# First expert's inputs from a selection product, and the state-space output product ordered by weight slot

### What is the reference?

```python
def hier_moe(xn, w_rg, w_re, w_g, w_u, w_d):
    ...
        lg = (t @ w_rg).astype(F32)
        gi = jnp.argmax(lg, axis=-1)
        ...
        top_p, top_i = lax.top_k(pe, MOE_TOPK)
        ...
        h = jax.nn.silu(jnp.einsum('nd,edf->nef', t, w_g)) * jnp.einsum('nd,edf->nef', t, w_u)
        h = h * gate[..., None].astype(h.dtype)
        return jnp.einsum('nef,efd->nd', h, w_d)
def odd_mixer(...):
    ...
    return yz.reshape(bsz, t, D_INNER).astype(xn.dtype) @ w_out, new_buf, s_fin
def reference(...):
    for layer in range(DEPTH):
        ...                       # layer 0: even_mixer, layer 1: odd_mixer
        hp = hp + yp
        hs = hs + ys
        ...
        hp = hp + ffn(rmsnorm(hp, norm_ffn[layer]))
        hs = hs + ffn(rmsnorm(hs, norm_ffn[layer]))
```

### What does the change do?

Expert 0's inputs no longer come from the table: a product of `ones` and `earlier` writes the row numbers 0 to 127 across bank 2, VectorE compares them with every token's place in expert 0 and so makes a zero-one matrix `picked`, and TensorE multiplies the token rows with it (`pick_x`: 24 products). Expert 1's rows and all later ones are scattered and read as before. The state-space output product now goes through the slots one by one, with all eight banks as accumulators, and the first expert weights of layer 1 are issued slot by slot as the slots come free; sums and logits of layer 1 move to banks 0 and 1 and to the last slot's pass.

```diff
@@ route_pe
             mm.then_inc(sem("routed"), 1)
+            pe.matmul(bank[2][:, 0:P], ones[:, :], earlier[:, :], start=True, stop=True)
             for i in range(4):
                 piece(i)
@@ route_dve
+            step(dve.tensor_scalar(rem, place[:, :, 0:1], -1.0, None, ALU.add))
+            for t in range(3):
+                own(dve.tensor_scalar(picked[:, t, 0:CAP[l]], bank[2][:, 0:CAP[l]], rem[:, t, :], None, ALU.is_equal))
             step(dve.tensor_copy(counts, bank[1][:, 48:64]))
@@ few_pe
+            def pick_x():
+                for half in range(2):
+                    for c in range(4):
+                        at = P * (4 * half + c)
+                        for t, n in TILES:
+                            mm = pe.matmul(bank[half][:, cap * c:cap * c + cap], xn_tok[0:n, t, at:at + P], picked[0:n, t, 0:cap],
+                                           start=(t == 0), stop=(t == 2))
+                    mm.then_inc(sem("xs_turned"), 1)
...
             pe.wait_ge(sem("moved_taken"), MOVES * l + 6)
-            turn_x(0, 0)
+            pick_x()
@@ few_act
+            act.sem_inc(sem("x0_rows"), 16)
+            take_x(0)
             act.wait_ge(sem("rows_moved"), 144 * l + 96)
-            load_x(0)
             load_x(1)
-            take_x(0)
             load_x(2)
@@ odd_out_pe
-            for c0 in (0, 4):
-                for s in (0, 2, 3, 1):
-                    slot_loaded(pe, s, 18 if s == 3 else 19)
-                    for c in range(c0, c0 + 4):
...
+            for i, s in enumerate((0, 2, 3, 1)):
+                slot_loaded(pe, s, 18 if s == 3 else 19)
+                for c in range(KC):
+                    if i == 0 and c == 4:
                         pe.wait_ge(sem("tails_taken"), 8)
+                    for k in range(4):
+                        mm = pe.matmul(bank[c][:, 0:NT], slot_f[s][:, k, P * c:P * c + P], y_cat[:, 4 * s + k, :],
+                                       start=(i == 0 and k == 0), stop=(i == 3 and k == 3))
+                    if i == 3:
+                        mm.then_inc(sem("odd_out"), 1)
+                        if c == 2:
+                            pe.wait_ge(sem("h_ready"), H_BEFORE[3] + 2)
+                        if c >= 2:
+                            route_part_pe(pe, 1, c - 2)
+                if i < 3:
+                    mm.then_inc(sem("odd_out"), 1)
+            route_part_pe(pe, 1, KC - 2)
             route_part_pe(pe, 1, KC - 1)
@@ sync engine
-            sp.wait_ge(sem("odd_out"), KC)
-            for e in range(2):
-                for q in range(3):
-                    expert_piece(sp, 1, e, e, q)
+            for n, e, q in ((1, 0, 0), (2, 0, 2), (3, 1, 0), (3 + KC, 0, 1)):
+                sp.wait_ge(sem("odd_out"), n)
+                expert_piece(sp, 1, e, e, q)
+            for q in (1, 2):
+                expert_piece(sp, 1, 1, 1, q)
```

More of the change, by code:

```diff
@@ L271, in route_rows_act @@
             act.wait_ge(sem("norm_sum"), k)
-            own.step_to(act.copy(route_rows[32:33, 0:NT], bank[7][32:33, 0:NT]), sem("norm_root"), k + 1)
+            own.step_to(act.copy(route_rows[32:33, 0:NT], bank[SUMS_BANK[k]][32:33, 0:NT]), sem("norm_root"), k + 1)
         def route_setup_dve(dve, own):
@@ L278, in route_setup_dve @@
                 own(dve.memset(order[:, :, i:i + 1], float(8 >> i)))
+        SUMS_BANK, LOGITS_BANK = {1: 7, 2: 7, 3: 0}, (6, 1)
         def route_part_pe(pe, l, c):
@@ L284, in route_part_pe @@
             pe.wait_ge(sem("xn_ready"), XN_BEFORE[1 + 2 * l] + c + 1)
-            mm = pe.matmul(bank[6][0:20, 0:NT], wr[:, l, c, :], xnT[:, c, 0:NT], start=(c == 0), stop=(c == KC - 1))
+            mm = pe.matmul(bank[LOGITS_BANK[l]][0:20, 0:NT], wr[:, l, c, :], xnT[:, c, 0:NT], start=(c == 0), stop=(c == KC - 1))
             if c == KC - 1:
@@ L293, in norm_part_pe @@
             for j in range(c.start, c.stop):
-                mm = pe.matmul(bank[7][:, cols], ones[:, :], sq[:, j, cols], start=(j == 0), stop=(j == KC - 1))
+                mm = pe.matmul(bank[SUMS_BANK[k]][:, cols], ones[:, :], sq[:, j, cols], start=(j == 0), stop=(j == KC - 1))
             if i == len(NORM_PARTS[k]) - 1:
@@ L1190, in build @@
         route_rows = part(8000, NTP)[0:33, :]
+        picked = part(9400, 3, 96)
         ROUTE_STEPS = 9
@@ L1307, in route_dve @@
             dve.wait_ge(sem("routed"), 3 * l + 1)
-            own.step_to(dve.tensor_copy(route_rows[0:20, 0:NT], bank[6][0:20, 0:NT]), sem("route_step"), route_step(l, ROWS))
+            own.step_to(dve.tensor_copy(route_rows[0:20, 0:NT], bank[LOGITS_BANK[l]][0:20, 0:NT]), sem("route_step"), route_step(l, ROWS))
             dve.wait_ge(sem("routed"), 3 * l + 2)
@@ L2420, in odd_out_pe @@
                 mm.then_inc(sem("tails_turned"), 1)
-            for c0 in (0, 4):
-                for s in (0, 2, 3, 1):
-                    slot_loaded(pe, s, 18 if s == 3 else 19)
-                    for c in range(c0, c0 + 4):
[L2425 to L2434, removed]
-                        pe.wait_ge(sem("tails_taken"), 8)
-                        for i in range(4):
-                            route_part_pe(pe, 1, i)
+            for i, s in enumerate((0, 2, 3, 1)):
+                slot_loaded(pe, s, 18 if s == 3 else 19)
+                for c in range(KC):
+                    if i == 0 and c == 4:
+                        pe.wait_ge(sem("tails_taken"), 8)
+                    for k in range(4):
[10 more added lines that the diff above has]
+            route_part_pe(pe, 1, KC - 2)
             route_part_pe(pe, 1, KC - 1)
@@ L2450, in odd_out_dve @@
             for c in range(KC):
-                dve.wait_ge(sem("odd_out"), c + 1)
-                own.step_to(dve.tensor_tensor(hT[:, c, :], hT[:, c, :], bank[c % 4][:, 0:NT], ALU.add), sem("h_ready"), H_BEFORE[3] + c + 1)
+                dve.wait_ge(sem("odd_out"), 3 + c + 1)
+                own.step_to(dve.tensor_tensor(hT[:, c, :], hT[:, c, :], bank[c][:, 0:NT], ALU.add), sem("h_ready"), H_BEFORE[3] + c + 1)
                 gained(dve, own, 1, c)
```

### What did one profiled run look like?

One profiled execution on the slowest core, in us unless ns is written; L12 is line 12 of the kernel. 1 busy time (PEld: TensorE's weight loads), 2 busy tenths in 40 slices (PEclk: granted clock), 3 DMA queues, 4 the chain that ended last, 5 costly groups with the idle time before them and its releaser, 6 DMA issues. The chain is left out here.

```text
span 1654.5 us, 33201 instructions
## 1 busy us (share of the span) xinstructions
PE 1397.8 (84%) x13741; PEld 917.3 (55%) x13741; DVE 612.2 (37%) x1458; ACT 368.3 (22%) x956; POOL 111.2 (7%) x187
## 2 busy tenths in 40 slices
PE   5999878878889486777839999999889479999995
PEld 3434546546556354454526666666566246666674
DVE  3325157676511210011124787778810301111112
ACT  1011234545420200000012344433210111110011
POOL 0001102332210100000020000000000100000001
PEclk9999967787889699889969999999889779999997
DMA  9367348897870699999992355555330779999983
GB/s 312 142 238 261 122 130 271 277 331 265 310 248 2 240 383 388 396 394 388 354 270 66 106 159 170 174 165 157 123 98 0 283 251 397 394 382 385 392 313 116
DMA packets 198630, 407.73 MB, mean 246 GB/s; under 512 B 14632, under 2 KB 101401, under 8 KB 198425
## 3 DMA queue, kind: packets, MB, share of 16 engines
q1 hardware_dynamic: 163760, 333.21, 55.8%
q0 software_dynamic: 14880, 48.98, 8.9%
q10 hardware_dynamic: 19836, 23.36, 4.8%
HBM read 363.86 MB, written 41.64 MB: 245 GB/s over the span
## 5 line engine op out<-in xcount | busy, mean ns | idle before, releaser
L1498 PE MATMUL four<-ring,arena 128*32 128x256 f32 x4096 | 259.4, 409 | 70.3 <-issue 68.7
L1498 PEld LDWEIGHTS four<-ring,arena 128*32 128x32 f32 x4096 | 165.0, 118 | 156.3 <-issue 105.1
L2029 PE MATMUL four<-xnT,ring 128*128 128x320 f32 x768 | 215.9, 435 | 0.0
L2029 PEld LDWEIGHTS four<-xnT,ring 128*128 128x128 f32 x768 | 142.5, 190 | 62.0 <-issue 8.0
L1518 PE MATMUL bank<-ring,arena 128*32 128x256 f32 x2560 | 144.8, 380 | 5.1 <-issue 2.7
L1621 DVE TENSOR_TENSOR arena<-arena,four 128x128 f32<-128x128 f32 x64 | 18.5, 289 | 321.6 <-ACT arena L1564 321.6
L1518 PEld LDWEIGHTS bank<-ring,arena 128*32 128x32 f32 x2560 | 96.5, 110 | 43.4 <-issue 9.6
L1564 ACT ACTIVATE arena<-four 128x128 f32<-128x128 f32 x64 | 17.8, 278 | 335.6 <-PE four L1498 335.6
L797 DVE STREAM_TRANSPOSE ring<-ring 128x1024 f32<-128x1024 f32 x64 | 76.3, 1225 | 37.4 <-PE four L897 15.4
L839 POOL DMA_DIRECT2D ring<-in_cache_v x128 | 69.0, 539 | 221.5 <-issue 195.1
L374 PE MATMUL four<-ring,xnT 128*128 128x512 f32 x160 | 72.9, 612 | 0.0
(11 more groups left out here) (413 smaller groups left out, 1873.0 us busy)
## 6 DMA issues: line engine op xcount, KB each, us to landing
ring<-in_w_expert_down SPq DMA_DIRECT2D x32, 2048.0 KB, 13.0
ring<-in_w_expert_gate SPq DMA_DIRECT2D x32, 2048.0 KB, 13.8
ring<-in_w_expert_up SPq DMA_DIRECT2D x32, 2048.0 KB, 19.1
ring<-in_cache_k SPq DMA_DIRECT2D x128, 256.0 KB, 4.5
ring<-in_cache_v POOLq DMA_DIRECT2D x128, 256.0 KB, 5.9
ring<-in_w_in_even SPq DMA_DIRECT2D x9, 2048.0 KB, 15.7
ring<-in_w_in_odd SPq DMA_DIRECT2D x16, 1024.0 KB, 10.0
ring<-in_w_in_odd SPq DMA_DIRECT2D x16, 512.0 KB, 10.8
```

Source lines behind the costliest of these rows:

```text
L1498: mm = pe.matmul(bank[2 + s][pair_rows(p), 0:256].rearrange("p (q n) -> p q n", q=2), x_in[par][:, k, 32 * s:32 * s + 32], w[:, :, k, P * ...
L2029: mm = pe.matmul(bank[c % 3][:, 0:NT], w[:, k, P * (c % 4):P * (c % 4) + P], xnT[:, k, 0:NT], start=(k == 0), stop=(k == KC - 1))
```

### How fast was the old version?

| what | value |
|---|---|
| time, median of three runs | 1663.73 us |
| profiled execution: its own time, and its span | 1656.64 us, 1654.5 us |
| busy share of TensorE, VectorE, ScalarE | 84%, 37%, 22% |
| TensorE idle until rows of the table have arrived (`turn_x`, L1484) | 44.4 us in two waits |
| state-space output product (L2428), records of 320 columns | 256 matmuls, busy 69.9 us; loads 190 ns each |
| 1216 to 1294 us (output product): TensorE busy; DMA rate | 78.00 of 78 us; 6 GB/s |
| 1310 to 1328 us: TensorE busy; granted clock; DMA rate | 0; 0.50; 412 GB/s |
| 640 to 830 us (experts of layer 0): TensorE busy; DMA rate | 146.00 of 190 us; 378 GB/s |
| 1360 to 1590 us (experts of layer 1): TensorE busy; DMA rate | 216.03 of 230 us; 389 GB/s |
| VectorE steps on small tiles in the router | 0.14 to 0.23 us each |

### What happened to the run time?

Run time went down by 1.2%.

The kernel after takes 1645.16 us, the median of four runs (1633.96 to 1651.53), against 1661.49 us for the kernel before in the same comparison. The ratio is 0.9884 with a 95% interval of 0.9841 to 0.9927, a gain of 12 to 26 us; the two medians differ by 16.3 us. The profiled execution took 1646.34 us, its span is 1644.5 us, 10.0 us shorter than before.

What follows compares the result with a forecast made beforehand. TensorE idles for expert 0's rows; behind that the weight stream decides. Gains of 7 to 8 us (layer 0) and 17 (layer 1), about 25, taken from 1656.6 to 1663.7 give 1632 to 1639; predicted 1636 us, range 1625 to 1649.

Steps and rivals of the forecast that it cites:

- this mechanism and its time: Layer 1: half the weights flow during the output product, the rest in by about 1313 us, so scatters land near 1319.
- put at 9 to 12 us: Product replacing the wait: 24 matmuls, 48 records, priced from 128x128 loads of 0.25 us (router) and 190 ns (dense output product).
- the product ends near 559 us and the first strip near 563 us, at the full clock rather than the half: Layer 0: end times of the product replacing expert 0's wait and of the first strip, at full clock.
- the strip was to end near 1323 us: Layer 1: product and first strip end about when expert 1's rows land, near 1323 us.
- Layer 0's gain of 7 to 8 us: Layer 0: expert 1's rows still wait for all scatters; its turn moves from 573.5 to about 566 us.
- Layer 1's gain of 17 us: Layer 1: issue of expert 2's weights moves from 1349.3 to about 1332 us.
- it reached the end whole: Behind the change the weight stream decides, 389 GB/s in layer 1's expert stage, so an earlier start should reach the end whole.
- its part in layer 1: Layer 1: the product replaces TensorE's 26.96 us idle before expert 0; it and the first strip end near 1323 us.
- The output product kept its time: State-space output product: the same work, so it should end as before.
- Forecast were 25 us: Whole kernel: layer 0's 7 to 8 us plus layer 1's 17 us, about 25 us in sum.

### Why was the prediction right in its direction and too large in its gain?

**The main cause of the gain is the early weight issue in layer 1.** In the kernel before, all six weight pieces of the first two experts, 12.6 MB, were issued when the output product ended, and the six scatters that write the token rows to the table in device memory left while DMA ran at about 410 GB/s. They took 10.0 us in the median to land. Issued slot by slot, half of the weights flow during the product, and the same scatters, which left no earlier, landed in 5.7 us. The rows were then read 25.3 us after the first issue behind the last output chunk instead of 32.2 us, and expert 2's weights left 11.9 us earlier (44.2 us after that issue instead of 56.1). With this part alone, and the rows read back as before, that interval was 44.9 us. With the selection product alone it was 49.7 us, and the scatters took 11.5 us. The prediction had this mechanism and its time: scatters landed near 1319 us, which is 25.8 us after the first issue in the profile it was read from, and 25.3 were measured. The times of the whole kernel don't separate the parts: the ratio was 0.9884 with both (0.9841 to 0.9927), 0.9905 with the product alone (0.9875 to 0.9936) and 0.9912 with the slot order alone (0.9879 to 0.9945). The stages do, from one profile each: beside layer 1's interval, the stretch from layer 0's first issue to the end was 15.7 us shorter than before with the slot order alone, 14.4 with both parts and 11.6 with the product alone.

**The selection product was mis-sized.** It was put at 9 to 12 us, from loads of 0.25 and 0.19 us, with the first strip behind it at the full clock. It took 13.4 us in layer 0 and 14.2 us in layer 1, and the strips took 6.2 and 6.4 us, as long as before (6.2 and 6.5), because the granted clock was 0.50 under both products and most of both strips. The load of 0.25 us had itself been read at a clock of 0.50: the same pair of loads that took 0.50 us there took 0.30 us in the kernel after, where the clock was 1.00. With TensorE kept busy up to the product by filling products, the one of layer 1 ran at 1.00 and took 8.1 us, the strip 3.7 us, and expert 2's weights left 7.0 us earlier. So the failed step is "the product ends near 559 us and the first strip near 563 us, at the full clock rather than the half": they ended at 567.9 and 574.8 us, in a profile that was 4.4 us later when it got there. In layer 1 the strip was to end near 1323 us, 29.8 us after the first issue; it ended 36.2 us after it, and 27.3 us with the filling products.

The Trainium skill, "TensorE: Matmul & The Clock Gate", Part 1, says that the throttled clock is the default state and that activity releases it. The traces agree in part: 13.35 us of selection products in 13.5 us left the clock at 0.50, and it rose only in the strip of 256-column products behind them.

**Layer 0's gain of 7 to 8 us was 3.1 us, and none of it reached the layer's end in that profile.** Expert 2's weights left 38.8 us after the first issue instead of 42.0, and 40.1 with the slot order alone, whose layer 0 has the code of before. In the run with the product alone, whose layer 0 has the same code, it was 37.4 us: there the router's last products still had the full clock, and the strip took 5.5 us. The weight stream behind it was as long as before: 241.1 us from expert 2's issue to the last expert's first strip, against 241.3. But that strip had waited 4.5 us, with DMA at 408 GB/s or more in the last 2.4 of them (the profile names no releaser; that it waited for its weights is inferred), found the clock at half (0.50 from 820 to 823 us), and took 6.6 us; before, it had waited 2.5 us and took 3.7. The timeline of the kernel after shows it:

```profile
820.40 6.62 PE L1514 MATMUL four<-ring,arena 128*32 128x256 f32 x64 [4.52 <-issue]
```

With the product alone that strip waited 2.46 us and took 3.8, and there the stage from the first issue to the gathered rows was 4.5 us shorter than before. But the run with the slot order alone, whose layer 0 is that of before, was also 2.7 us shorter there. How much of the 3.1 us the change gives at the layer's end stays open.

**Layer 1's gain of 17 us was 11.9, and it reached the end whole.** From expert 2's issue to the gathered rows the stage took 285.9 us against 286.6. What was missing is the clock: with the filling products, and 1.00 under the product, this interval was 18.9 us shorter than before. The prediction also gave the product its part in layer 1; beside the early weights it brought only 0.6 us, as it ended 28.8 us after the first issue, just when the rows read from memory arrive without it.

**The output product kept its time, as forecast.** From the first turn of its tails to the last chunk it took 81.6 us, against 82.7, with one step of sums and logits (1.4 us) fewer ahead of the last chunk.

**The sum.** Forecast were 25 us; the change's own stages and the tail gave 14.4 us in the two profiles (10.0 plus 4.4 lost ahead of the change), and the runs a ratio of 0.9884, or 19 us, with 12 to 26 us in the interval. The measured 1645.16 us lies at the slow end of the range of 1625 to 1649. No errors cancelled: both layers gave less than forecast, and the range was wide enough for it.

### What carries over to other kernels?

When a wait for data is replaced by computing the same data, price the work at the clock that the engine has there, and ask when the data would have come once what delayed it is gone. Here two remedies met at one wait: after the early weights, the product had only 0.6 us left to win in layer 1. Where an engine leaves a sparse stage for a dense one, work that keeps it busy in the gaps can pay: eight useless products per layer took layer 1's interval from 44.2 to 37.2 us, and the ratio was 0.981 (0.9776 to 0.9845) where the change alone had 0.9884 (0.9841 to 0.9927), in two separate comparisons whose intervals just touch. Filling products without the selection product were not run.

### What did the runs show of the hardware that was not expected?

Back-to-back products of 64 or 96 columns, each with a fresh load (two thirds of them 128x128, one third 64x128), did not bring the clock back: 48 records took 13.35 and 14.19 us at 0.50 throughout. In layer 0 with the filling products the clock even fell from 1.00 to 0.50 at about 559.5 us, inside such a row of products that had no gap, while in layer 1 it stayed at 1.00 for the product's whole 8.1 us. The unchanged start of the program, up to the first weight issue after layer 0's output product, took between 536.1 and 543.0 us in five profiles; that spread is nearly half of the measured gain of 16.3 us, and only the lengths of single stages could tell the two parts apart.
